# RMSNorm statistics of three norms: squares summed over the chunks on Pool in f32, then one f32 matmul

## What was changed

The new class `SumStats` takes the place of `Stats` for the 512 prompt frames of the three norms in all tiles (the sample frames of tile 0 and the set-up norms keep `Stats`). Act squares each chunk in f32, the first straight into `sqa`, the others into one of six `tmpf` buffers (out_proj) or of two `sqb` buffers; Pool adds each of the 15 others to `sqa`. At the end one f32 matmul with a matrix of 1/D sums the partitions. In out_proj the squares move from DVE to Act.

```diff
@@ -303,6 +303,9 @@
     xst = RA.tensor("xst_sb", [128, 4, 512], F32, OV)
     for s_ in range(4):
         RA.span(("xst", s_), OV + 2048 * s_, 2048)
+    sqb = RA.tensor("sqb_sb", [128, 2, 512], F32, 20 * ACTB + 16)
+    for s_ in range(2):
+        RA.span(("sqb", s_), 20 * ACTB + 16 + 2048 * s_, 2048)
     hsh = RA.tensor("hsh_sb", [128, 88, 4, 2], F32, OV + 4096)
     RA.span("hsh", OV + 4096, 88 * 32)
     hx = RA.tensor("hx_sb", [128, 4, 4, 18], F32, OV + 4096 + 2816)
@@ -340,12 +343,14 @@
     honesb = sb("honesb_sb", [128, 128], BF16)
     onesD = sb("onesD_sb", [128, 128], BF16)
     hist = sb("hist_sb", [128, 88, 2], F32)
+    sqa = sb("sqa_sb", [128, 512], F32)
+    onesF = sb("onesF_sb", [128, 128], F32)
     cols = sb("cols_sb", [128, 64], F32)
     print("[build] sbuf bytes remaining", nc.sbuf_bytes_remaining, flush=True)
 
     ps = [nc.alloc_psum_tensor(f"ps{i}", [128, 512], F32) for i in range(8)]
 
-    st = {"mm": 0, "tmp": 0, "pb": 0, "wb": 0, "ev": 0, "hx": 0, "col": 0, "su": 0}
+    st = {"mm": 0, "tmp": 0, "pb": 0, "wb": 0, "ev": 0, "hx": 0, "col": 0, "su": 0, "sq": 0}
     resv = set()
 
     def next_mm():
@@ -462,6 +467,7 @@
     S.op("pool", lambda e: e.memset(cols[:, 0:1], EPS), writes=["cols"])
     S.op("pool", lambda e: e.memset(cols[:, 1:2], -0.5), writes=["cols"])
     S.op("pool", lambda e: e.memset(onesb[:], 1.0), writes=["onesb"])
+    S.op("pool", lambda e: e.memset(onesF[:], 1.0 / D), writes=["onesF"])
 
     def rkeys(c0, n):
         return [("rinv", v) for v in (False, True) if (c0 + n > 512 if v else c0 < 512)]
@@ -510,6 +516,36 @@
                 resv.discard(self.b[si])
 
     RI = [("rinv", False), ("rinv", True)]
+
+    class SumStats:
+
+        def __init__(self, in_tmp):
+            self.in_tmp = in_tmp
+            self.n = 0
+
+        def chunk(self, src, keys):
+            if self.n == 0:
+                S.op("act", lambda e: e.activation(sqa[:], src, AF.Square), reads=keys, writes=["sqa"])
+            else:
+                if self.in_tmp:
+                    t = next_tmp()
+                    sq, kq = tmpf[:, t, 0:512], [("tmpf", t)]
+                else:
+                    i = st["sq"] % 2
+                    st["sq"] += 1
+                    sq, kq = sqb[:, i, :], RA.keys(("sqb", i))
+                S.op("act", lambda e: e.activation(sq, src, AF.Square), reads=keys, writes=kq)
+                S.op("pool", lambda e: e.tensor_tensor(sqa[:], sqa[:], sq, ALU.add), reads=kq + ["sqa"], writes=["sqa"])
+            self.n += 1
+
+        def end(self):
+            assert self.n == 16
+            b = next_mm()
+            mm(b, ps[b][:, 0:512], onesF[:], sqa[:], True, True, ["onesF", "sqa"])
+            S.op("act", lambda e: e.activation(rinv[:, 0:512], ps[b][:, 0:512], AF.Ln, bias=cols[:, 0:1], scale=1.0),
+                 reads=pk(b) + ["cols"], writes=rkeys(0, 512))
+            S.op("act", lambda e: e.activation(rinv[:, 0:512], rinv[:, 0:512], AF.Exp, scale=-0.5),
+                 reads=rkeys(0, 512), writes=rkeys(0, 512))
 
 
     stt = Stats([(0, 512), (512, NEXT)])
@@ -1097,7 +1133,8 @@
         return (xT[:, k, a:a + n], X(k)) if kind == "m" else (xTe[:, k, a - 512:a - 512 + n], XE(k))
 
     def out_proj(sets, first):
-        stt = Stats([(0, 512), (512, NEXT)] if first else [(0, 512)])
+        stt = SumStats(True)
+        ste = Stats([(512, NEXT)]) if first else None
         for c2 in range(0, 16, 2):
             wv, wk = wload("w_out", 0, 16, c2 * 128, (c2 + 2) * 128)
             for cc in range(2):
@@ -1112,8 +1149,13 @@
                     ap, ky = xsrc(kind, c, a, m)
                     S.op("act", lambda e, ap=ap, a=a, m=m, c=c: e.activation(xn[:, c, a:a + m], ap, AF.Copy, scale=gcols[:, 16 + c:17 + c]),
                          reads=ky + ["gcols"], writes=[("xn", c)])
-                    stt.chunk(0 if kind == "m" else 1, ap, ky, "dve")
+                    if kind == "m":
+                        stt.chunk(ap, ky)
+                    else:
+                        ste.chunk(0, ap, ky, "dve")
         stt.end()
+        if first:
+            ste.end()
 
     def conv_first(c, th, ta):
 
@@ -1229,7 +1271,8 @@
             last = ga1 == 11
             if last:
                 side("mid")
-                stt = Stats([(0, 512), (512, NSB)] if first else [(0, 512)])
+                stt = SumStats(False)
+                ste = Stats([(512, NSB)]) if first else None
             for f2 in range(0, 16, 2):
                 banks = [[next_mm() for _ in dsets] for _ in range(2)]
                 for s0, s1 in halves:
@@ -1247,14 +1290,14 @@
                             S.op("dve", lambda e, ap=ap, b=b, off=off, m=m: e.tensor_tensor(ap, ps[b][:, off:off + m], ap, ALU.add),
                                  reads=pk(b) + ky, writes=ky)
                     if last:
-                        stt.chunk(0, xT[:, f, :], X(f), "act")
+                        stt.chunk(xT[:, f, :], X(f))
                         if first:
-                            stt.chunk(1, xTe[:, f, 0:NSB], XE(f), "act")
+                            ste.chunk(0, xTe[:, f, 0:NSB], XE(f), "act")
                 if last:
                     side("down")
         if first:
             extra_slots(False)
-        return stt
+        return [stt, ste] if first else [stt]
 
     def final_out(i, first):
         for k in range(16):
@@ -1288,10 +1331,10 @@
             return s_
 
         def up():
-            stt = Stats([(0, 512)])
+            stt = SumStats(False)
             for k in range(16):
                 s_ = load(k)
-                stt.chunk(0, xst[:, s_, :], RA.keys(("xst", s_)), "act")
+                stt.chunk(xst[:, s_, :], RA.keys(("xst", s_)))
                 if k % 2 == 1:
                     yield "up"
             yield "up"
@@ -1359,7 +1402,8 @@
         side = next_norm(i + 1, 2 if first else 4, "act" if i < 3 else "pool") if i + 1 < n_main else (lambda what: None)
         stt = ffn(sets, first, side)
         wl = vb_loads() if i + 1 < n_main else None
-        stt.end()
+        for x in stt:
+            x.end()
         final_out(i, first)
         if i + 1 < n_main:
             x_resid(i + 1)
```

## The computation

```python
def rms_norm(x, g):
    x32 = x.astype(jnp.float32)
    inv = lax.rsqrt(jnp.mean(x32 * x32, axis=-1, keepdims=True) + EPS)
    return (x32 * inv).astype(x.dtype) * g

# xn = rms_norm(x); [q|k|v|u|vb|gA|gB] = xn @ w_in
# x = x + (sigmoid(gA) * (A @ w_branch_a) + sigmoid(gB) * (S @ w_branch_b)) @ w_out
def conv_ffn(x, h_hist, norm_g, w_up, conv_w, conv_b, w_down):
    h = rms_norm(x, norm_g) @ w_up
    h_ext = jnp.concatenate([h_hist, h], axis=1)
    hc = conv_b + sum(conv_w[t] * h_ext[:, t:t + T] for t in range(CONV_W))
    gate, val = jnp.split(hc, 2, axis=-1)
    return x + (jax.nn.gelu(gate, approximate=False) * val) @ w_down, ...
# y = rms_norm(x) with the final gain
```

## Baseline

| | us |
|---|---|
| median of three runs | 7957.94 |
| lowest | 7954.83 |
| profiled execution, its time | 7940.01 |
| its span, slowest core | 7938.5 |
| PE busy (matmul) | 7257.4 (91%) |
| DVE busy | 3158.9 (40%) |
| Act busy | 2076.9 (26%) |
| Pool busy | 294.7 (4%) |
| spans of the eight cores | 7902.6 to 7938.5 |

### Its profile

How to read it: one execution, slowest core, us unless ns; L and a number is a source line. 1 busy time by engine, 2 the same in 40 slices (tenths; PEclk the granted TensorE clock), 3 DMA queues, 4 the chain that set the end, 5 groups by cost and what they waited for, 6 DMA issues and landing times.

```text
span 7938.5 us, 105151 instructions; the slowest of 8 cores (7902.6 to 7938.5 us)
## 1 busy us (share of the span) xinstructions
PE 7257.4 (91%) x36913; PEld 3557.9 (45%) x36913; DVE 3158.9 (40%) x5486; ACT 2076.9 (26%) x4614; POOL 294.7 (4%) x496
## 2 busy tenths in 40 slices
PE   5869987889978899889999899999999899999998
PEld 3447765434433444334444444444444444444443
DVE  2222835323442234432445226532445226432445
ACT  1321412222231222312223313322223313322222
POOL 0000000000000000000000000000000000000000
PEclk8979998999988999999999999999999999999999
DMA  7578985558967478663445344553445344453443
GB/s 182 120 147 166 168 159 113 182 131 196 195 166 200 118 199 205 180 201 117 165 154 192 132 164 146 168 191 117 160 160 192 123 160 145 170 200 130 153 155 133
DMA packets 260531, 1281.09 MB, mean 161 GB/s; under 512 B 32688, under 2 KB 38448, under 8 KB 158512
## 3 DMA queue, kind: packets, MB, share of 16 engines
q1 hardware_dynamic: 186304, 964.99, 35.7%
q0 software_dynamic: 54960, 276.59, 20.2%
q10 hardware_dynamic: 18752, 32.78, 1.4%
HBM read 1351.36 MB, written 165.86 MB: 191 GB/s over the span
## 4 chain that ended last, share of the span: by engine, by line
PE 75%; DMA 13%; DVE 6%; issue 3%; ACT 2%; SPq 1%; DVEq 0%; ACTq 0%; POOL 0%; POOLq 0%
PE ps L388 75%; DMA xst_sb<-xT 5%; DMA wbuf_sb<-wblk 3%; DMA wbuf_sb<-wscr 3%; DVE tmpf_sb L1128 2%; SPq L93 1%; DVE xT_sb L1261 1%; DVE tmpf_sb L1214 1%; DMA tmpf_sb<-mk 1%; ACT tmpf_sb L818 0%; DVE tmpf_sb L674 0%; DMA VC_sb<-cv 0%; DVE tas_sb L1155 0%; DMA wscr<-wbuf_sb 0%; ACT tmpf_sb L1122 0%
## 5 line engine op out<-in xcount | busy, mean ns | idle before, releaser
L388 PE MATMUL ps<-xn_sb,wbuf_sb 128*128 128x512 bf16 (+1 forms) x19968 | 4139.1, 365 | 110.0 <-DMA wbuf_sb<-wscr 72.6
L388 PEld LDWEIGHTS ps<-xn_sb,wbuf_sb 128*128 128x128 bf16 x19968 | 1952.0, 98 | 2145.3 <-issue 185.0
L388 PE MATMUL ps<-act_sb,wbuf_sb 128*128 128x512 bf16 (+2 forms) x10552 | 2190.7, 364 | 119.4 <-DMA wbuf_sb<-wblk 88.7
L388 PEld LDWEIGHTS ps<-act_sb,wbuf_sb 128*128 128x128 bf16 x10552 | 1026.9, 98 | 1220.6 <-issue 162.5
L1128 DVE SCALAR_TENSOR_TENSOR tmpf_sb<-tmpf_sb,convp_sb 128x512 f32<-128x512 f32 x1408 | 1051.9, 748 | 315.1 <-ACT tmpf_sb L1120 163.0
L1214 DVE TENSOR_TENSOR tmpf_sb<-ps,rinv_sb 128x512 f32<-128x512 f32 (+2 forms) x792 | 499.9, 631 | 566.1 <-PE ps L388 556.2
L1088 DVE TENSOR_TENSOR tmpf_sb<-ps,tmpf_sb 128x512 f32<-128x512 f32 (+1 forms) x288 | 181.4, 639 | 1147.1 <-PE ps L388 1116.3
L1122 ACT ACTIVATE tmpf_sb<-tmpf_sb,convp_sb 128x512 f32<-128x512 f32 x704 | 571.4, 812 | 0.7
L1120 ACT COPY tmpf_sb<-hist_sb 128x2 f32<-128x2 f32 x704 | 134.4, 191 | 1565.0 <-DVE tmpf_sb L1214 1564.8
L388 PE MATMUL ps<-wbuf_sb,xn_sb 128*128 128x512 bf16 (+1 forms) x2112 | 489.7, 389 | 38.8 <-DVE tmpf_sb L674 34.3
L1247 DVE TENSOR_TENSOR xT_sb<-ps,xT_sb 128x512 f32<-128x512 f32 (+2 forms) x288 | 180.7, 631 | 833.8 <-PE ps L388 830.4
(11 more groups left out here) (131 smaller groups left out, 2701.3 us busy)
## 6 DMA issues: line engine op xcount, KB each, us to landing
wbuf_sb<-wscr SPq DMA_DIRECT2D x549, 1024.0 KB, 5.5
wbuf_sb<-wblk POOLq DMA_DIRECT2D x143, 1024.0 KB, 13.5
wscr<-wbuf_sb SPq DMA_DIRECT2D x84, 1024.0 KB, 9.1
wbuf_sb<-wscr SPq DMA_DIRECT2D x94, 768.0 KB, 4.7
wbuf_sb<-wscr SPq DMA_DIRECT2D x94, 640.0 KB, 4.6
wbuf_sb<-wscr SPq DMA_DIRECT2D x84, 512.0 KB, 5.5
xT_sb<-xT SPq DMA_DIRECT2D x144, 256.0 KB, 8.7
y<-xT_sb SPq DMA_DIRECT2D x128, 256.0 KB, 4.4
```

Of the source, the lines that this page charges most:

```text
L388: S.op("pe", lambda e: e.matmul(out, lhsT, rhs, start=start, stop=stop, skip_group_check=skip), reads=reads, writes=pk(b))
```

## Forecast, written ahead of the run

PE was taken to bound most tiles, Act's xst loads the stretch beside tiles 0 to 2's second w_up group. Sum: 7958 - 25 + 190 + 160 + 360 + 45 + 80 = 8768 us; predicted 8760, range 8380 to 9080.

## On the chip

Change in run time: +9.1%.

The kernel after took 8679.2 and 8685.2 us, against 7954.8 and 7957.9 us before: a ratio of 1.091, 95% interval 1.087 to 1.096. (Runs in which one die of the chip ran at a lower clock, for either kernel, are left out of every ratio here.) The traces compared are of executions of 7940.0 us and 8679.2 us, core 1 in both.

What follows compares the result with a forecast made beforehand.

Steps and rivals of the forecast that it cites:

- out_proj, 190 us, and 45 for the first load behind it: Tiles 0 to 2: about 15 late weight loads in out_proj cost 190 us, the first w_up load afterwards 45 us.
- The last w_down group, 160 us: Tiles 0 to 2: 18 pairs of columns with late weight loads cost 220 us, less 60 us already waited there.
- The second w_up group, 360 us: Tiles 0 to 2: weights requested after two xst landings leave PE idle some 17 us a pair, 21 pairs, 360 us.
- Tiles 3 to 6, 80 us, for xst loads that lose their lead: Tiles 3 to 6: xst loads in the same Pool queue lose their lead, 20 us a tile, 80 us.
- Net gain 25 us from the matmuls taken off PE: Removing 368 matmuls saves 85 us of PE; less f32 matmuls (5 to 42 us) and norm ends (40 us), some 25.
- No loss, if the ring of weight buffers and SyncE's copies cover the delay: Strongest rival, whole kernel: delay covered, only PE's saving counts, 7930 us; chances given: same 0.07, faster 0.03.

## Review

### Why the prediction was right

The main cause of the loss is the place of the new adds in Pool's instruction stream. Pool also issues the weight loads of the first three tiles. Where an add is emitted between two loads, the second load waits for a chunk to be computed, evicted, squared and added, so it is issued when PE already needs it. PE's wait for such loads rose from 116 to 910 us, and the kernel took 1.091 times the time before. With the adds moved to DVE it fell back to 118 us and the kernel to 1.011 times the time before; with the adds kept but cut to one column the kernel stayed at 1.078; with the loads emitted one pair of column blocks earlier and all else kept it took 1.017 times.

**Sum and range.** The prediction said 8760 us and 8380 to 9080; measured were 8679 and 8685. It priced a gap, the time for which PE stands idle before a load that was issued late, at about 3 us of chain (eviction, square, add) and 9.4 us of landing, 12 to 13 us. The mechanism and this price held. That the sum came within 1% is partly luck: terms that were too high (beside w_up above all) stand against a term that was too low (out_proj) and a gain that did not come.

**out_proj, 190 us, and 45 for the first load behind it.** In the first three tiles out_proj grew by 225 us. PE waited 199 us there for Pool's loads, in 16 gaps of 12.4 us, close to the 15 that were priced; some 30 us more are PE's own work, slowed by a lower clock, which had no term. The first w_up group behind it grew by 32 us, of which only 12 are waits for Pool's loads: 45 was too much. The last five tiles, in which Pool issues no weight load, grew by 5 us each in this stage as well, at the norm's end.

**The last w_down group, 160 us.** Measured 155. PE waited 192 us for Pool's loads, in 18 gaps as forecast, against 60 us of waits before, mostly for the squares; the rest is mostly slower work of PE.

**The second w_up group, 360 us.** Measured 276. This is the term that was mis-sized, and not by its gaps: PE waited 411 us for Pool's loads in this stage of the first three tiles, in 25 gaps of 16.4 us, where the sum had 21 of 17. But in the kernel before PE had already waited 140 us in the same stage, and those waits are gone: 276 us net. The sum took 60 us off for such waits in the last w_down group and nothing here. Most of them were waits for Act, which stood in line for the x chunks of the next tile (total us, times, longest):

```profile
PE ps L388 <- ACT tmpf_sb L1120: 66.7, 9, 10.9
...
PE ps L388 <- ACT hx_sb L1145: 50.8, 6, 14.0
```

The x chunks also land sooner than before. In tile 1 Act's wait for them was, before:

```profile
ACT pbf_sb L486 <- DMA xst_sb<-xT: 92.8, 16, 11.2
```

and after:

```profile
ACT sqb_sb L537 <- DMA xst_sb<-xT: 42.3, 15, 4.0
...
ACT sqa_sb L528 <- DMA xst_sb<-xT: 2.3, 1, 2.3
```

The 16 DMA engines were 69% busy in this stage before and 43% after. That the lower load is the reason for the shorter landings was not tried by itself.

**Tiles 3 to 6, 80 us, for xst loads that lose their lead.** The last five tiles lost 64 us, and the lost lead is a part of it. In the last w_down group of these tiles DVE scales the next tile's x chunks between its evictions, and the loads of these chunks stand behind Pool's adds. In tile 4 DVE waited 48.5 us for them in this group, and not at all before. The chain at the group's end (start, duration us):

```profile
5924.31 3.96 DMA xst_sb<-xT
5929.03 0.69 DVE xT_sb L1290
5929.92 0.64 ACT sqb_sb L537
5930.76 1.27 POOL sqa_sb L538
...
5934.98 1.27 POOL sqa_sb L538
5936.49 2.06 PE ps L393 x2
```

PE had ended its last matmul of the group at 5923 us and stood idle for 13.5 us until the sum was there. Four such waits make 61 of the 83.8 us that PE waited for the sum over the last five tiles; for the squares it had waited 12.5 us there before (6.9 + 5.6). How much of the lost lead shows hangs on the length of the add, for which the prediction had nothing in these tiles. With the adds cut to one column, in the same place, DVE still waited 46.1 us for the chunks in tile 4, but the four waits of PE came to 29 us and the five tiles took 14 us less than before. With the adds on DVE, where no load stands behind them, the four waits were 11 us. The full adds also slow DVE down at the end of w_up: PE waited 28.4 us for its products over these tiles, and not at all before or with the one-column adds.

**Net gain 25 us from the matmuls taken off PE.** This step failed. The last tile has no norm of a next tile beside it and took 892 us before and after: out_proj and the last w_down group are 3 us shorter each, the first w_up group 5 and the final scaling 3 us longer. With the new sums in tiles 3 to 7 alone the kernel was 1.1% slower, not faster. The prediction took 2 us for a norm's end. At the end of tile 4's out_proj (start us, us, engine, line, operation; in brackets the idle time before it and its releaser):

```profile
5451.84 1.26 POOL L538 TENSOR_TENSOR sqa_sb<-sqa_sb,tmpf_sb 128x512 f32<-128x512 f32 x1 [2.36 <-ACT tmpf_sb L537]
...
5453.38 2.04 PE L393 MATMUL ps<-sqa_sb,onesF_sb 128*128 128x512 f32 x2 [3.95 <-POOL sqa_sb L538]
```

It is 3.95 us of waiting and 2.04 us for the f32 matmul, which runs as two instructions (the prediction had put it at one to eight times a bf16 matmul's 0.23 us; it is nine times that): 6 us, against 16 matmuls of 0.22 us, 3.5 us, that it saves. Half of the 2.04 us is the wait's doing: the granted clock was 0.50 during this matmul, whereas at the mixer norm of the same tile PE had worked up to it, the clock was 1.00, and the same two instructions took 1.02 us. With the adds on DVE, where they are shorter and no load stands behind them, the last five tiles do gain: 29 us between the two traces, 18 us on the mean of the eight cores.

**No loss, if the ring of weight buffers and SyncE's copies cover the delay.** They don't: five buffers are of no use to a load that isn't issued.

### What to carry to other kernels

An engine that issues DMAs is a queue: before you give it compute, list the loads that stand behind each new instruction in program order, and what that instruction waits for. A small operation with late inputs takes away the prefetch of every load after it, however short it is; price it as the chain up to it and one landing per load (here 12 us together), not by its own time. If the work has to be there, emit the next loads ahead of it, and take work off the busiest engine only if the chain that then ends the stage isn't longer than what is saved.

### What the runs showed of the hardware

**The gaps also cost clock.** Stretch, PE busy time and granted clock (PEclk) of tile 1's out_proj, before:

```profile
1865.00:1922.00 57.00, 54.41 (x252) 24.00 (x250) 20.45 (x31) 10.83 (x15) 3.17 (x6) 1.00 1.01 203
```

and after:

```profile
2141.00:2284.00 143.00, 65.67 (x234) 25.54 (x232) 9.94 (x15) 18.23 (x30) 19.49 (x20) 0.70 0.37 81
```

With 18 matmuls fewer PE was busy for 11 us more: after a gap of 11 us or so it works for a while at the lower of its two levels (1.2 GHz), where a matmul takes its turn every 0.43 us, before it is back at 2.4 GHz and 0.21 us. After the gap that ended at 2175.72 us the granted clock was 0.51 from 2176 to 2180 us and 1.00 from 2181 to 2185 us. The stage grew by 87 us, of which 11 are this. The prediction had no term for it.

**Pool's add and DVE slow each other.** Tile 4, after:

```profile
5719.34 1.60 DVE L1170 SCALAR_TENSOR_TENSOR tmpf_sb<-tmpf_sb,convp_sb 128x512 f32<-128x512 f32 x2
...
5722.80 2.42 DVE L1170 SCALAR_TENSOR_TENSOR tmpf_sb<-tmpf_sb,convp_sb 128x512 f32<-128x512 f32 x2
5722.85 1.81 POOL L538 TENSOR_TENSOR sqa_sb<-sqa_sb,sqb_sb 128x512 f32<-128x512 f32 x1 [268.68 <-ACT sqb_sb L537]
```

A pair of DVE operations took 2.42 us instead of 1.60, and the add 1.81 instead of 1.26. In the last five tiles DVE's product of two SBUF tiles took 780 ns on average, 693 before and 693 with the one-column adds. The Trainium skill, SBUF — State Buffer, "SBUF: two separate sides", says that a DVE operation with two SBUF inputs and a GpSimd operation that reads SBUF exclude each other for a whole instruction; these rows agree with it, with some 0.6 to 0.8 us a collision.

**Pool's add takes 1.1 to 1.3 us** where DVE's takes 0.69 us. The Trainium skill, GPSIMD Engine Reference, "Elementwise — side-by-side cycle accounting", gives about 2.6 cycles an element for a two-input operation at 1.2 GHz, an estimate of 1.1 us for 512 elements. The shortest adds in out_proj, 1.08 us, agree; the median add there takes 1.17 us.
